# VectorE instead of GpSimd makes the low parts of the second block's weights

**Trace summary.** The page is one execution under the profiler, slowest core; times in us unless marked ns, Lnnn a source line. Parts: engine busy times, 40 slices in busy tenths (PEclk is TensorE's granted clock), DMA queues, the critical chain, the costliest instruction groups (busy, mean ns, idle before and its releaser), DMA issues.

```text
span 2630.7 us, 33916 instructions
## 1 busy us (share of the span) xinstructions
PE 2255.4 (86%) x14948; PEld 1681.0 (64%) x14948; DVE 629.0 (24%) x1217; ACT 589.7 (22%) x660; POOL 859.4 (33%) x212
## 2 busy tenths in 40 slices
PE   6899899877666777777675999999999999999998
PEld 2568667443222223333222998899897998899897
DVE  4213322311111111111113033523212033523211
ACT  1111210000000000000001444443333444443332
POOL 1000000000000000000001756578777856578776
PEclk9788899778877778877776999999999999999999
DMA  9535134499999999999997744456655744456553
GB/s 338 156 131 183 64 109 178 179 428 428 429 429 429 429 429 428 429 428 429 428 429 305 252 145 144 123 174 193 200 179 190 237 144 145 127 170 195 190 184 136
DMA packets 236701, 680.09 MB, mean 259 GB/s; under 512 B 8748, under 2 KB 153142, under 8 KB 211313
## 3 DMA queue, kind: packets, MB, share of 16 engines
q1 hardware_dynamic: 233905, 671.54, 67.4%
q0 software_dynamic: 2400, 6.41, 1.0%
q10 hardware_dynamic: 288, 0.53, 0.1%
HBM read 673.85 MB, written 4.59 MB: 258 GB/s over the span
## 4 chain that ended last, share of the span: by engine, by line
PE 66%; DMA 28%; DVE 4%; ACT 1%; issue 1%; POOL 0%; SPq 0%; DVEq 0%; ACTq 0%
PE bank L1691 64%; DMA arena_sb<-w_exp 17%; DMA ring_sb<-w_exp 10%; PE bank L1694 2%; DVE arena_sb L1007 1%; DVE arena_sb L1010 1%; DMA ring_sb<-w_in 0%; DVE bank L1010 0%; DVE x_sb L1010 0%; ACT ring_parts L880 0%; DMA ring_sb<-w_ffn_gate 0%; DMA arena_sb<-hy_skip 0%; POOL ring_parts L694 0%; DMA ring_sb<-w_ada 0%; DVE sm_sb L1495 0%
## 5 line engine op out<-in xcount | busy, mean ns | idle before, releaser
L694 POOL TENSOR_TENSOR ring_parts<-ring_sb,ring_parts 128x2048 fp32r<-128x2048 f32 x186 | 848.7, 4573 | 1406.9 <-ACT ring_parts L880 1406.8
L1691 PE MATMUL bank<-arena_sb 128*32 128x256 f32 (+8 forms) x3550 | 561.3, 539 | 156.4 <-DMA arena_sb<-w_exp 109.9
L1691 PE MATMUL bank<-hT_parts,ring_parts 128*128 128x256 f32 x3264 | 595.1, 284 | 0.0
L1691 PE MATMUL bank<-arena_parts,ring_parts 128*128 128x256 f32 x2544 | 572.1, 283 | 0.0
L1691 PEld LDWEIGHTS bank<-arena_sb 128*32 128x32 f32 (+4 forms) x3550 | 319.8, 181 | 365.9 <-DMA arena_sb<-w_exp 150.4
L1691 PEld LDWEIGHTS bank<-hT_parts,ring_parts 128*128 128x128 f32 x3264 | 510.3, 191 | 1.6 <-issue 1.5
L1691 PE MATMUL bank<-ring_sb,arena_sb 128*32 128x512 f32 (+2 forms) x2336 | 308.7, 621 | 151.3 <-DMA ring_sb<-w_exp 139.4
L1691 PEld LDWEIGHTS bank<-arena_parts,ring_parts 128*128 128x128 f32 x2544 | 422.1, 192 | 0.6 <-issue 0.5
L880 ACT CAST ring_parts<-ring_sb 128x2048 fp32r<-128x2048 f32 x186 | 350.0, 1888 | 277.4 <-DMA ring_sb<-w_ffn_gate 71.9
L1691 PEld LDWEIGHTS bank<-ring_sb,arena_sb 128*32 128x32 f32 (+1 forms) x2336 | 90.6, 128 | 360.4 <-DMA ring_sb<-w_exp 219.1
L1007 DVE TENSOR_TENSOR arena_sb<-bank,arena_sb 128x512 f32<-128x512 f32 (+4 forms) x209 | 129.9, 644 | 774.0 <-PE bank L1691 709.6
(11 more groups left out here) (212 smaller groups left out, 984.3 us busy)
## 6 DMA issues: line engine op xcount, KB each, us to landing
arena_sb<-w_exp SPq DMA_DIRECT2D x96, 2048.0 KB, 35.6
ring_sb<-w_exp SPq DMA_DIRECT2D x96, 2048.0 KB, 35.6
ring_sb<-w_in SPq DMA_DIRECT2D x112, 1024.0 KB, 5.4
ring_sb<-w_ada SPq DMA_DIRECT2D x24, 1024.0 KB, 14.1
ring_sb<-w_ffn_gate SPq DMA_DIRECT2D x22, 1024.0 KB, 5.3
ring_sb<-w_ffn_up SPq DMA_DIRECT2D x22, 1024.0 KB, 5.3
ring_sb<-w_ffn_down SPq DMA_DIRECT2D x22, 1024.0 KB, 4.8
ring_sb<-w_ret_proj SPq DMA_DIRECT2D x16, 1024.0 KB, 5.7
```

The lines of the kernel that those rows point to most:

```text
L694: g.tensor_tensor(low, half(n)[0], high.bitcast(F32), ALU.subtract).then_inc(s["lo_ready"], 1)
L1691: return M.matmul(o, l, r, start=first, stop=last)
```

**Timings so far.**

| | before |
|---|---|
| time, median of 3 runs | 2637.87 us (2630.97 to 2639.56) |
| the profiled execution's own time | 2632.43 us |
| its span | 2630.7 us |
| mean granted TensorE clock | 0.899 of full |
| busy PE / DVE / ACT / POOL | 2255.4 / 629.0 / 589.7 / 859.4 us |

**Computes.**

```python
def second_block(x, rel_bias, w_in, b_in, w_attn_proj, w_ret_proj, w_out, ln1_g, ln1_b,
                 w_ffn_gate, w_ffn_up, w_ffn_down, ln2_g, ln2_b):
    for l in range(DEPTH_2):           # 2 layers
        mix = _hybrid_mixer(x, ...)    # x @ w_in -> attention (18 heads), retention (4 heads), gates; @ w_out
        x = _layer_norm(ALPHA * x + mix, ln1_g[l], ln1_b[l])
        ffn = _swiglu(x, w_ffn_gate[l], w_ffn_up[l], w_ffn_down[l])
        x = _layer_norm(ALPHA * x + ffn, ln2_g[l], ln2_b[l])
    return x
```

**Change tried.** GpSimd's loop over the pieces goes. VectorE makes the same subtraction, piece by piece, from calls of `low_parts(count)` set between its other operations: before it takes a unit, two pieces ahead of it, and at fixed points in loops and layer norms. Each subtraction still waits for ScalarE's `hi_ready`, now with all of VectorE's later work behind it.

```diff
@@ gpsimd
-            for n in range(len(halves)):
-                pool.wait_ge(s["hi_ready"], n + 1)
-                low, high = half(n, ring_r)
-                g.tensor_tensor(low, half(n)[0], high.bitcast(F32), ALU.subtract).then_inc(s["lo_ready"], 1)
@@ vector, layer_norm
                 for i in range(3):
                     if i != early or early < 2:
+                        if i == 3 - early:
+                            low_parts(halves_by(f"{name}.last") + 1)
                         ins = summed(i)
                 normed(0, ins)
+                low_parts(halves_by(f"{name}.last") + AHEAD)
                 if early == 2:
                     summed(2)
                 if turned:
                     low_x(turned, 0, n0)
                 normed(1, summed(3))
@@ vector
+            low_made = [0]
+
+            def low_parts(count):
+
+                for n in range(low_made[0], min(count, len(halves))):
+                    dve.wait_ge(s["hi_ready"], n + 1)
+                    low, high = half(n, ring_r)
+                    tt(low, half(n)[0], high.bitcast(F32), ALU.subtract).then_inc(s["lo_ready"], 1)
+                low_made[0] = max(low_made[0], count)
+
+            def take2(name, i=0):
+
+                low_parts(halves_by(name, i) + AHEAD)
+                return take(name, i)
...
+            low_parts(AHEAD)
             for l in range(DEPTH_2):
...
-                        b = take(f"va{l}", 2 * i + t)
+                        b = take2(f"va{l}", 2 * i + t)
...
+                low_parts(halves_by(f"qka{l}", 8) + AHEAD)
...
+                low_parts(halves_by(f"gate{l}", 1) + AHEAD)
                 next_root(8)
                 for h in range(RH):
+                    low_parts(halves_by(f"gate{l}", 2 + h) + AHEAD)
...
+                for i in range(6, 8):
+                    low_parts(halves_by(f"gate{l}", i) + AHEAD)
                 for c in range(8):
+                    low_parts(halves_by(f"gr{l}.{c}") + AHEAD)
...
+                low_parts(halves_by(f"mixo{l}", 1) + AHEAD)
                 layer_norm(f"mixo{l}", ...)
...
                 for i in range(2, NF // 2):
+                    low_parts(halves_by(f"ffg{l}.{i}") + AHEAD)
                     dve.wait_ge(s["freed_act"], U.count[U.at(f"ffg{l}.{i}")])
                     split_product(hFp, i, f"ffu{l}.{i}", gtmp[:, i % 2])
...
+                low_parts(halves_by(f"down{l}.last"))
                 layer_norm(f"down{l}", ...)
```

More of the change, by code:

```diff
@@ L1488, in layer_norm @@
                 held = {}
+                early = [i for i in range(3) if order[i][1] == 1][0]
                 def summed(i):
@@ L1517, in normed @@
                         dve.sem_inc(s["freed_dve"], 1)
-                early = [i for i in range(3) if order[i][1] == 1][0]
                 for i in range(3):
                     if i != early or early < 2:
+                        if i == 3 - early:
+                            low_parts(halves_by(f"{name}.last") + 1)
                         ins = summed(i)
                 normed(0, ins)
+                low_parts(halves_by(f"{name}.last") + AHEAD)
                 if early == 2:
@@ L1549, in split_product @@
             def split_product(pair, i, name, other):
-                b = take(name)
+                b = take2(name)
                 link(tt(b[:], b[:], other))
                 split(pair, i, b)
+            low_parts(AHEAD)
             for l in range(DEPTH_2):
@@ L1596, in _ @@
                             hh = sum(QKR_AT[:j]) + i
-                            b2 = take(f"qkr{l}.{j}", i)[:].rearrange("p (q t) -> p q t", q=2)
+                            b2 = take2(f"qkr{l}.{j}", i)[:].rearrange("p (q t) -> p q t", q=2)
                             dve.wait_ge(s["rot_biased"], RH * 2 * l + hh + 1)
@@ L1608, in _ @@
                         v = vr[:, i % 2, 512 * n:512 * n + 512]
-                        give(tt(v, take(f"vr{l}.{j}", i)[:], v, ALU.add))
+                        give(tt(v, take2(f"vr{l}.{j}", i)[:], v, ALU.add))
                     dve.wait_ge(s["exp_done"], HPG * l + j + 1)
@@ L1645, in _ @@
                 for i in range(4):
-                    give(tt(merged2[:, 2 * i:2 * i + 2].rearrange("p k t -> p (k t)"), take(f"mixA{l}", i)[:],
+                    give(tt(merged2[:, 2 * i:2 * i + 2].rearrange("p k t -> p (k t)"), take2(f"mixA{l}", i)[:],
                             gates2[:, 2 * i:2 * i + 2].rearrange("p k t -> p (k t)")))
@@ L1649, in _ @@
                     m = merged2[:, 2 * i:2 * i + 2].rearrange("p k t -> p (k t)")
-                    b = take(f"mixB{l}", i)
+                    b = take2(f"mixB{l}", i)
                     if i == 0:
@@ L1660, in _ @@
                 for t in range(2):
-                    b = take(f"ffun{l}", t)
+                    b = take2(f"ffun{l}", t)
                     dve.wait_ge(s["freed_act"], U.count[U.at(f"ffgn{l}", t)])
```

**Outcome.** Slower: a run takes 0.75% more time than it did.

| | before | after |
|---|---|---|
| time, median | 2634.42 us (2630.86 to 2639.56, 4 runs) | 2654.03 us (2652.47 to 2657.91, 4 runs) |
| ratio, 95% interval | | 1.0075 (1.0051 to 1.0099) |
| span of the profiled execution | 2630.7 us | 2650.7 us |
| busy PE / DVE / ACT / POOL | 2255.4 / 629.0 / 589.7 / 859.4 us | 2259.3 / 1001.8 / 590.0 / 10.7 us |

The kernel became slower by 0.75%, about 20 us. The page after has these two VectorE groups, which answer to the earlier trace rows: the 186 low parts, and the group of 128x512 operations as before.

The account below looks back on a forecast made before the run. The prediction took TensorE to bound the second block. Its terms, minus 3 to 4, plus 8 and plus 0 to 4 us, were summed to plus 4 to plus 5 us, about 2642 us, range 2630 to 2658.

Parts of the forecast that it names:

- TensorE bounds the second block, so little can be won: Second block: TensorE busy 197.75 and 196.51 of 200 us; over two layers quicker low parts could give back about 12 us.
- A low part on VectorE costs at most 2.6 us: The 186 subtractions, 4.57 us each on GpSimd, take at most 2.6 us each on VectorE, 480 us in all.
- the 80% forecast: In two 200 us stretches of the second block, VectorE stays under 80% busy with 70 and 90 us of low parts added.
- Quicker low parts give 3 to 4 us back: Feed-forward start: a piece ready about 2 us sooner ends a TensorE wait by 1.78 us, about twice: minus 3 to 4 us.
- Layer norms and the block's start cost 8 us: A low part in VectorE's order delays TensorE about 2 us at each of three layer norms and the block's start.
- In attention some drains come late, but eight banks hide it: 0 to 4 us; the gate stage has no term: Attention: some drains come late, eight banks should hide most of it, plus 0 to 4 us; nothing was put for the gates.

**Why the prediction's direction held and its largest term was elsewhere.**

The prediction said 2642 us, with 2630 to 2658 as its range and a chance of 0.57 for a time within 0.3% of the kernel before; 2654 lies near the upper end and is 0.75% slower. That the range held is owed to its width: no term of the sum held the largest loss. The sum itself was also added up too low: its terms, minus 3 to 4, plus 8 and plus 0 to 4 us, give plus 4 to plus 9, not plus 4 to plus 5. The main cause of the measured loss is a queue, not a load: in each layer VectorE stops for ScalarE's square root of the retention norm (14.70 us), the fifth gate piece's low part stands behind that wait, and TensorE is idle 5.1 us and then runs 5.2 to 5.6 us at half clock; the stage became 7.7 and 7.1 us longer in the two layers. With that low part and the next moved ahead of the wait, nothing else changed, the kernel took 2637.23 us, 14.7 us less by the ratios; and the kernel before, with nothing changed but that GpSimd waits for the same root before it makes that low part, took 2656.79 us for 2632.22.

**TensorE bounds the second block, so little can be won.** Right. The kernel before had a few microseconds of idleness per 200 us, and the best variant, with the two gate pieces ahead of the wait and the layer norms' six low parts back on GpSimd, took 2627.84 us, about 5 us less.

**A low part on VectorE costs at most 2.6 us.** It took 2.27 us, and VectorE's busy share of the two stretches read before came to 57 and 65%, under the 80% forecast. The estimate held, and the time to spare did not help: the loss came from VectorE's order.

**Quicker low parts give 3 to 4 us back.** About right: TensorE's two waits of 1.8 us for GpSimd at the start of the feed-forward became waits of 0.4 us for VectorE. On the chain, from the last transposes of the first layer norm to the long product of the feed-forward, 27.75 us became 26.28 in both layers, 2.9 us in all. What else is in the 5 us of the best variant is open.

**Layer norms and the block's start cost 8 us.** The mechanism was right for the layer norms and the sum was near. On the chain the norms took 1.5 us more in layer 0's first norm, 4.4 us between the layers, where two low parts stand on the chain and not one, and 3.5 us in layer 1's first norm. Of this last figure 2.0 us are a weight transfer that came late in this execution, with a cause that stays open; with the same order in the norms and only the gate pieces moved, that norm cost 1.5 us. So 7.4 us belong to the order; the medians of the kernels with and without these six low parts on VectorE (gate pieces moved in both) differ by 10.5 us. In both first norms the quicker feed-forward start paid 1.5 us back, so their stretches read 0.0 and +2.0 us. The start of the block cost 0.1 us. There four scalar-tensor-tensor operations of VectorE took 6.99 us beside GpSimd's first low part, and take 2.74 us now, which pays for the two low parts (4.48 us) that follow them.

**In attention some drains come late, but eight banks hide it: 0 to 4 us; the gate stage has no term.** This is where the prediction failed: it put the retention and gates at nothing, without a reason, and they hold 14.8 of the 20 us. Attention itself took 0.3 and 1.2 us longer in the two layers, within the term, but the chain shows no late drain there: one low part per layer stands on it (2.21 us at 1596.48 and 2200.11), which costs 0.6 us. Layer 1's 1.2 us are not shown to be the change's, since the kernel in which only GpSimd waits has them too. The term looked at what VectorE empties, and left out the other thing that the change hands to it: what TensorE reads. A full bank can wait while seven others are free; a weight piece was made only two ahead, and at 5.76 us per piece TensorE had used up that lead while VectorE stood 14.70 us. The 18.31 us for which VectorE already waited there in the kernel before were visible in its trace. They cost nothing then, because nothing that TensorE needed stood behind them, and the prediction did not ask what would.

**The clock.** The prediction counted idle time alone. Before the stall of 5.1 us the granted clock was 1.00; in the 5.2 us behind it, it was 0.50, the lower of the two levels (1.2 and 2.4 GHz), and 0.99 after that. This added 2.6 us, half of the stall's own length again. The Trainium skill, page "TensorE: Matmul & The Clock Gate", section "What's actually happening", says that the clock has these two levels and follows TensorE's own recent activity; the trace agrees, with 1.00 before the idle time and 0.50 behind it.

**What to carry to other kernels.**

When work moves from an idle engine to a busier one, go through the receiving engine's program and list its long waits, above all waits on an engine that itself waits for the consumer: whatever stands behind such a wait is late by all of it, however low the busy share is. A producer of what TensorE reads needs the same care as an engine that empties its banks, and more where its lead is only two pieces. The cure is to put the producing step ahead of the wait; it cost nothing here, because the cast that the low part needs was there early: VectorE made the two gate pieces in time in which it had stood idle before, and the root came no later.

**What the runs showed of the hardware that was not expected.**

While GpSimd made a low part, some VectorE operations on the same on-chip memory (SBUF) took several times as long. In the kernel before, the retention norm's scaling (pairs of 128x512 operations) reads so, the first pair ahead of two of GpSimd's low parts, the second beside them; behind it the first pair in the kernel after:

```profile
1691.66 1.13 DVE L1639 TENSOR_SCALAR arena_sb<-arena_sb,sm_sb 128x512 f32<-128x512 f32 x2
1692.95 5.32 DVE L1639 TENSOR_SCALAR arena_sb<-arena_sb,sm_sb 128x512 f32<-128x512 f32 x2 [0.16 <-DVE arena_sb L1639]
1693.26 9.49 POOL L694 TENSOR_TENSOR ring_parts<-ring_sb,ring_parts 128x2048 fp32r<-128x2048 f32 x2 [2.67 <-ACT ring_parts L880]
```

```profile
1691.55 1.13 DVE L1657 TENSOR_SCALAR arena_sb<-arena_sb,sm_sb 128x512 f32<-128x512 f32 x2
```

One operation takes 0.55 us alone and up to 4.74 us beside GpSimd, 4.2 us more, near the 4.6 us of one GpSimd low part; without GpSimd none of the 16 takes over 0.55 us. The 16 together took 33.4 us before and 8.7 us after. Operations that read a PSUM bank were not held up: in the first layer norm of the kernel before, two operations from a bank took 1.65 us at 1836.19, inside a GpSimd low part that ran from 1834.36 to 1838.94, and their like took 1.65 us in the kernel after, where GpSimd is idle. The Trainium skill, page "SBUF — State Buffer", section "SBUF: two separate sides", says that VectorE and GpSimd share a port pair, which whichever starts first holds for a whole instruction while the other is blocked; for VectorE it names operations in a two-port mode, and those with two inputs in SBUF beside a GpSimd operation that reads SBUF. The trace agrees with that in these numbers, but no run here shows in which mode the scaling ran. At the block's start the four scalar-tensor-tensor operations, with two inputs in SBUF, took 4.25 us longer beside GpSimd (6.99 for 2.74). On the chain of the kernel before only 2.53 us stand between ScalarE's cast and VectorE's next operation there, so no more than that can have reached TensorE. What it cost elsewhere was not measured.
